# Token transposes moved between the slices of the modulation product, with scale and shift applied in place

## The edit

The 24 transpose jobs move from behind the columns to between the slices: group 0 after slice 3, group 1 after slice 4, group 2 after slice 6. Their evictions become plain copies, and the gain and shift are applied afterwards, in place in `hT`: VectorE takes five of the eight blocks of latent tokens and ScalarE three, GpSimd takes the context tokens. The first input product waits for these block by block. The bias is added by TensorE, as a product with a single row of ones that opens each group's sums; `mod_rows` becomes a copy, and for the first group ScalarE makes half of it. The columns are made with the transpose form of the matmul. Token rows are loaded after the slices as 2, 2, 3 and 3 blocks instead of five pairs.

```diff
@@ -139,7 +139,7 @@
         colA1, colB1 = at(o + .1875, KT, 2), at(o + .25, KT, 2)
         colA2, colB2 = at(o + .3125, KT), at(o + .34375, KT)
         ssq, rstd = at(o + .375, 16), at(o + .4375, 16)
-        epst = at(o + .5, 1)
+        epst, bias_one = at(o + .5, 1), at(o + .515625, 2)
         ropet, cacc, kn = at(149, NT, P), at(131, 2, L), at(51, TA, KVH, HD)
         ktmp, qtmp = at(56, TA, KVH, HD), [at(59, QH, HD), at(61, QH, HD)]
         sqc, lstd = at(141, 2, 2, 512), [at(141, 512), at(145, 512)]
@@ -163,6 +163,7 @@
         s_pads, s_cs = sem("s_pads"), sem("s_cs")
         s_slice, s_modrow, s_cols, s_colv = sem("s_slice"), sem("s_modrow"), sem("s_cols"), sem("s_colv")
         s_gates = sem("s_gates")
+        s_modA, s_modD, s_modC, s_row2 = sem("s_modA"), sem("s_modD"), sem("s_modC"), sem("s_row2")
         s_ssq, s_std, s_rstd, s_xn = sem("s_ssq"), sem("s_std"), sem("s_rstd"), sem("s_xn")
         s_pj, s_pja, s_pjd = sem("s_pj"), sem("s_pja"), sem("s_pjd")
         s_tap, s_tapt, s_tapv, s_col, s_gain, s_rope = (sem("s_" + n) for n in ("tap", "tapt", "tapv", "col", "gain", "rope"))
@@ -240,21 +241,16 @@
                 kind, i, j, e = jobs[n]
                 if e != me:
                     continue
-                if n == 0 or n == 1:
-                    eng.wait_ge(s_colv, 2)
                 eng.wait_ge(s_pj, n + 1)
                 b = jbank(n)
                 done = s_pja if e == "A" else s_pjd
                 if kind == "xT":
                     a0, na = GROUPS[i]
-                    w = 1 if i == 0 else 0
                     dst, src = hT[:, j, a0 * P:(a0 + na) * P], b[:, 0:na * P]
                     if e == "A":
-                        nc.scalar.activation(dst, src, ACT.Identity, bias=colB1[:, j, w:w + 1],
-                                             scale=colA1[:, j, w:w + 1]).then_inc(done, 1)
+                        nc.scalar.activation(dst, src, ACT.Copy).then_inc(done, 1)
                     else:
-                        nc.vector.tensor_scalar(dst, src, colA1[:, j, w:w + 1], colB1[:, j, w:w + 1],
-                                                ALU.mult, ALU.add).then_inc(done, 1)
+                        nc.vector.tensor_copy(dst, src).then_inc(done, 1)
                     continue
                 if kind == "gg":
                     if n >= 28:
@@ -286,6 +282,20 @@
                 else:
                     nc.vector.tensor_copy(dst, src).then_inc(done, 1)
 
+        MODULATED = {"D": (0, 2, 4, 6, 7), "A": (1, 3, 5)}
+
+        def modulated(eng, me):
+
+            eng.wait_ge(s_colv, 2)
+            eng.wait_ge(s_pja, evacuated(23, "A"))
+            eng.wait_ge(s_pjd, evacuated(23, "D"))
+            for k in MODULATED[me]:
+                v = hT[:, k, LC:]
+                if me == "A":
+                    nc.scalar.activation(v, v, ACT.Identity, bias=colB1[:, k, 0:1], scale=colA1[:, k, 0:1]).then_inc(s_modA, 1)
+                else:
+                    nc.vector.tensor_scalar(v, v, colA1[:, k, 0:1], colB1[:, k, 0:1], ALU.mult, ALU.add).then_inc(s_modD, 1)
+
         def bump(eng, s, ins, n):
 
             ins.then_inc(s, 1)
@@ -420,19 +430,19 @@
 
             def bias_in(g):
                 if g:
-                    sp.wait_ge(s_modrow, g)
-                sp.dma_start(modb[0:2, :], drow(mod_b[0:1, g * 2048:(g + 1) * 2048], 2)).then_inc(s_modb, 16)
+                    sp.wait_ge(s_slice, KT * (g - 1) + 1)
+                sp.dma_start(modb[0:1, :], mod_b[0:1, g * 2048:(g + 1) * 2048]).then_inc(s_modb, 16)
 
             def x_in(a):
                 src = ctx_in[0, a * P:(a + 1) * P, :] if a < NCT else x[0, (a - NCT) * P:(a - NCT + 1) * P, :]
                 sp.dma_start(xin[:, a, :], src).then_inc(s_x[a], 16)
 
             bias_in(0)
-            for s in range(5):
+            for s, rows in enumerate(((0, 1), (2, 3), (4, 5, 6), (7, 8, 9))):
                 slice_in(s)
-                x_in(2 * s)
-                x_in(2 * s + 1)
-            for s in range(5, 8):
+                for a in rows:
+                    x_in(a)
+            for s in range(4, 8):
                 slice_in(s)
             wv = w_in.rearrange("a (k p) n -> p (a k) n", p=P)
             sp.dma_start(wB[:, :, C_GV - C_AB:], wv[:, :, C_GV:C_Z]).then_inc(s_w12b, 16)
@@ -450,6 +460,7 @@
                 slice_in(s)
                 if s == 17:
                     bias_in(2)
+                    sp.wait_ge(s_modrow, 2)
                     sp.dma_start(gate_dram[0:1, :], modrow[0:1, 0:D]).then_inc(s_gates, 16)
             sp.wait_ge(s_slice, SLICES)
             sp.dma_start(w3, wv[:, :, C_Z:D_IN]).then_inc(s_w3, 16)
@@ -462,7 +473,14 @@
         def _(pool):
             nc.gpsimd.memset(eps_h[:, 0:1], EPS)
             nc.gpsimd.memset(eps_h[:, 1:2], 64 * EPS)
+            nc.gpsimd.memset(bias_one, 1.0)
             nc.gpsimd.memset(epst, EPS).then_inc(s_pads, 1)
+            pool.wait_ge(s_colv, 2)
+            pool.wait_ge(s_pja, evacuated(23, "A"))
+            pool.wait_ge(s_pjd, evacuated(23, "D"))
+            for k in range(KT):
+                v = hT[:, k, 0:LC]
+                nc.gpsimd.tensor_scalar(v, v, colA1[:, k, 1:2], colB1[:, k, 1:2], ALU.mult, ALU.add).then_inc(s_modC, 1)
             pool.wait_ge(s_tapt, 1)
             for v in (cvg[:, :, 0:15], cvg[:, :, 15 + L:30 + L]):
                 nc.gpsimd.memset(v, 0.0)
@@ -507,6 +525,8 @@
             act.wait_ge(s_pads, 1)
             nc.scalar.activation(cS, cT, ACT.Silu).then_inc(s_cs, 1)
             for a in range(TA):
+                if a == 6:
+                    evac_jobs(act, "A", 0, 8)
                 act.wait_ge(s_x[a], 16)
                 if a:
                     act.wait_ge(s_ssq, a)
@@ -523,7 +543,13 @@
                 act.wait_ge(s_sc, SW * (m + 1))
                 nc.scalar.activation(qkvT[:, m, 0:1284], sacc, ACT.Silu).then_inc(s_silu, 1)
 
-            evac_jobs(act, "A", 0, J_QKV)
+            evac_jobs(act, "A", 8, 24)
+            act.wait_ge(s_slice, KT)
+            for j in range(2, 4):
+                last = nc.scalar.activation(modrow[0:2, j * 512:(j + 1) * 512], psum[32 * j:32 * j + 2, 0, :], ACT.Copy)
+            last.then_inc(s_row2, 1)
+            modulated(act, "A")
+            evac_jobs(act, "A", 24, J_QKV)
             for m in range(6):
                 n = J_QKV + 3 * m
                 evac_jobs(act, "A", n, n + 2)
@@ -574,15 +600,12 @@
         def _(dve):
             def mod_rows(g):
                 dve.wait_ge(s_slice, 8 * (g + 1))
-                dve.wait_ge(s_modb, 16 * (g + 1))
                 if g:
                     dve.wait_ge(s_cols, g)
                 if g == 2:
                     dve.wait_ge(s_gates, 16)
-                for j in range(4):
-                    last = nc.vector.tensor_tensor(modrow[0:2, j * 512:(j + 1) * 512],
-                                                   psum[32 * j:32 * j + 2, g, :],
-                                                   modb[0:2, j * 512:(j + 1) * 512], ALU.add)
+                for j in range(4 if g else 2):
+                    last = nc.vector.tensor_copy(modrow[0:2, j * 512:(j + 1) * 512], psum[32 * j:32 * j + 2, g, :])
                 last.then_inc(s_modrow, 1)
 
             def mod_cols(g):
@@ -606,10 +629,10 @@
                 dve.wait_ge(s_rstd, g + 1)
                 for a in range(a0, a0 + na):
                     nc.vector.tensor_scalar(xin[:, a, :], xin[:, a, :], rstd[:, a:a + 1], None, ALU.mult).then_inc(s_xn, 1)
+                evac_jobs(dve, "D", KT * g, KT * (g + 1))
             mod_rows(0)
             mod_cols(0)
-            dve.wait_ge(s_colv, 2)
-            evac_jobs(dve, "D", 0, 24)
+            modulated(dve, "D")
             dve.wait_ge(s_tapt, 1)
             nc.vector.tensor_copy(dwT, psum[:, 3, 64:64 + 2 * CW].rearrange("p (m j) -> p m j", m=2))
             nc.vector.tensor_copy(gwT, psum[:, 3, 128:128 + 6 * SW].rearrange("p (m j) -> p m j", m=6)).then_inc(s_tapv, 1)
@@ -737,11 +760,16 @@
         def _(pe):
             def mod_slice(s):
                 g, kt = divmod(s, KT)
+                if kt == 0:
+                    pe.wait_ge(s_modb, 16 * (g + 1))
+                    for j in range(4):
+                        nc.tensor.matmul(psum[32 * j:32 * j + 2, g, :], bias_one[0:1], modb[0:1, j * 512:(j + 1) * 512],
+                                         start=True, stop=False)
                 pe.wait_ge(s_ring[s % 3], 16 * (s // 3 + 1))
                 for j in range(4):
                     last = nc.tensor.matmul(psum[32 * j:32 * j + 2, g, :], cS[:, :, kt],
                                             ring[:, s % 3, j * 512:(j + 1) * 512],
-                                            start=kt == 0, stop=kt == KT - 1)
+                                            start=False, stop=kt == KT - 1)
                 last.then_inc(s_slice, 1)
 
             def mod_columns(g):
@@ -749,6 +777,8 @@
                 pe.wait_ge(s_modrow, g + 1)
                 if g:
```

(44 more changed lines are left out.)

## The computation

```python
mod_l = silu(c) @ mod_w + mod_b            # one row of 6 x 1024, for latent tokens
mod_c = silu(c_ctx) @ mod_w + mod_b        # the same for context tokens
sh1, sc1, g1, sh2, sc2, g2 = split(mod)    # of each row
h_l = rms_norm(x, norm1_g) * (1 + sc1_l) + sh1_l
h_c = rms_norm(ctx, norm1_g) * (1 + sc1_c) + sh1_c
proj = h @ w_in                            # 2320 columns: three parallel groups of heads
...                                        # convolution, DeltaNet, attention, w_out, mixture of experts
```

## The kernel as it stood

| | before |
|---|---|
| time, median of 3 runs | 1688.54 us (1687.23 to 1689.17) |
| span of the profiled execution | 1683.0 us |
| TensorE matmul busy over the span | 1407.7 us (84%) |
| VectorE busy over the span | 731.0 us (43%) |
| ScalarE busy over the span | 375.2 us (22%) |
| GpSimd busy over the span | 396.5 us (24%) |

### One profiled run, no edit

One profiled execution on the slowest core, in us unless ns is written; L12 is line 12 of the kernel. 1 busy time (PEld: TensorE's weight loads), 2 busy tenths in 40 slices (PEclk: granted clock), 3 DMA queues, 4 the chain that ended last, 5 costly groups with the idle time before them and its releaser, 6 DMA issues. The chain is left out here.

```text
span 1683.0 us, 23065 instructions
## 1 busy us (share of the span) xinstructions
PE 1407.7 (84%) x9280; PEld 754.7 (45%) x9280; DVE 731.0 (43%) x1108; ACT 375.2 (22%) x743; POOL 396.5 (24%) x430
## 2 busy tenths in 40 slices
PE   3999999998999895779889985399984898998970
PEld 0634457466454443436779433233331343343330
DVE  2258565854556654944748636311100111111117
ACT  3201112123443444613522112011100011010103
POOL 0000001442656756823557000000000000000005
PEclk9899999998999998989979997699997999999995
DMA  9633300005950000235120403999999989999947
GB/s 364 242 125 129 109 0 0 1 1 184 349 173 1 0 1 10 55 109 57 16 102 4 163 0 117 420 424 428 425 429 428 426 350 413 426 429 427 427 191 299
DMA packets 111140, 347.27 MB, mean 206 GB/s; under 512 B 41870, under 2 KB 74797, under 8 KB 94900
## 3 DMA queue, kind: packets, MB, share of 16 engines
q1 hardware_dynamic: 91850, 309.61, 46.9%
q0 software_dynamic: 6112, 22.02, 3.4%
q10 hardware_dynamic: 13072, 14.16, 2.7%
HBM read 290.98 MB, written 54.80 MB: 205 GB/s over the span
## 5 line engine op out<-in xcount | busy, mean ns | idle before, releaser
L2729 PE MATMUL psum<-arena 128*32 128x512 f32 (+2 forms) x2256 | 456.9, 619 | 64.7 <-DMA arena<-in_expert_w_up 23.8
L2729 PEld LDWEIGHTS psum<-arena 128*32 128x32 f32 (+2 forms) x2256 | 165.3, 135 | 326.0 <-issue 323.2
L804 PE MATMUL psum<-arena 128*128 128x512 f32 (+1 forms) x416 | 166.2, 556 | 1.0 <-DVE arena L256 1.0
L899 POOL TENSOR_TENSOR arena<-arena 128x512 f32<-128x512 f32 x112 | 145.3, 1320 | 90.7 <-DVE arena L917 67.3
L2661 DVE TENSOR_TENSOR arena<-arena,psum 128x512 f32<-128x512 f32 x21 | 14.4, 687 | 334.1 <-PE psum L2729 334.1
L2569 POOL DMA_INDIRECT arena<-normed_rows,arena x22 | 20.8, 944 | 540.9 <-PE psum L2720 484.1
L381 DVE TENSOR_REDUCE q_hl<-psum 128x1 fp32r<-128x1280 f32 x64 | 94.6, 1478 | 73.2 <-PE psum L373 73.2
L804 PEld LDWEIGHTS psum<-arena 128*128 128x128 f32 x416 | 78.7, 193 | 88.1 <-issue 80.2
L966 ACT ACTIVATE arena<-psum 128x512 f32<-128x512 f32 x160 | 86.8, 598 | 79.3 <-PE psum L1013 79.2
L2672 DVE SCALAR_TENSOR_TENSOR small<-psum,small,arena 128x512 f32<-128x512 f32 x42 | 29.6, 746 | 137.3 <-PE psum L2729 137.3
L811 PE MATMUL psum<-arena 128*128 128x512 f32 (+1 forms) x256 | 84.8, 487 | 0.0
(11 more groups left out here) (395 smaller groups left out, 1869.3 us busy)
## 6 DMA issues: line engine op xcount, KB each, us to landing
arena<-in_expert_w_gate SPq DMA_DIRECT2D x34, 2048.0 KB, 34.2
arena<-in_expert_w_up SPq DMA_DIRECT2D x34, 2048.0 KB, 29.5
arena<-in_expert_w_down SPq DMA_DIRECT2D x34, 2048.0 KB, 32.8
expert_out<-small SPq DMA_DIRECT2D x1, 28672.0 KB, 87.0
arena<-in_mod_w SPq DMA_DIRECT2D x24, 1024.0 KB, 5.8
expert_out<-small ACTq DMA_DIRECT2D x21, 512.0 KB, 10.2
arena<-in_w_in SPq DMA_DIRECT2D x2, 3072.0 KB, 11.0
arena<-in_x SPq DMA_DIRECT2D x8, 512.0 KB, 13.9
```

The lines of the kernel that those rows point to most:

```text
L804: last = nc.tensor.matmul(b[:, 0:nt], w[:, k, i * P:(i + 1) * P], hT[:, k, t0:t0 + nt], **flags)
L899: nc.gpsimd.tensor_tensor(acc[:, p % 2, b], acc[:, p % 2, b], pT[:, order2(p, j, b) % 8], ALU.add).then_inc(s2_add, 1)
L2729: last = nc.tensor.matmul(psum[c:c + m, bank, :], lhs[:, k, c:c + m], w.rearrange("p (k f) -> p k f", k=n)[:, k, cols], start=k == 0, stop ...
```

## Measured

Run time went down by 0.98%.

The changed kernel takes 1672.40 us (median of 4 runs, 1667.76 to 1673.17) against 1688.56 us: a ratio of 0.9902, 95% interval 0.9889 to 0.9915, or 16.2 us less. The profiled execution spans 1665.9 us against 1683.0.

What follows compares the result with a forecast made beforehand. TensorE's order of work was taken to set the pace. 14.9 us removed, less 4 for late slices, 1 for scale and shift and 1 for clock, gave about 10 us: 1678.5 us, range 1673.5 to 1683.0.

Steps and rivals of the forecast that it cites:

- the form of the columns: First set of modulation columns, after the last slice: transposes take 4.3 us instead of 6.98, saving 2.7 us.
- the 14.9 us that it had removed: Before the first input product: 10.81 us of taps and transposes, 1.4 of bias add, 2.7 of columns leave TensorE's path.
- the sum: The forecast's net gain: 14.9 - 4 - 1 - 1 = about 9 to 10 us, given as 10.
- 10.81 us of transposes: Taps and 80 token transposes before the first input product, moved between slices whose loads end near 39 regardless: 10.81 us saved.
- carries to the end: From the first input product on TensorE stays busy, so the net gain of 10 us was expected to reach the end.
- bias step: After the last slice, VectorE's 2.78 us bias add becomes copies shared by two engines, about half, saving 1.4 us.
- the low clock: Products starting at the columns' granted clock of 0.50 would lose some 2 us more; half counted, 1 us.
- Slice 8: In the modulation product, TensorE meets the slices late: its end near 44 instead of 40.2, costing 4 us.
- evictions and normalisations: Among the slices: ten second-group evictions of 1.06 us and four normalisations of 0.75 us before third-group transposes delay TensorE.
- ring of waits: Strongest slower case: evictions, normalisations and slices wait on each other, last slice 15 us later, about 1693 us; slower chance 0.04.
- in-place scale and shift: Before the first input product: it waits for parts of 0.75 to 1.06 us apiece on two engines, costing about 1 us.

## Afterwards

### Why the prediction missed its range

The forecast was faster by about 10 us, at 1678.5 us, in a range down to 1673.5. The kernel took 1672.4 us, 16.2 us less than before. The direction held; the size of the main terms did not.

**The main cause is the form of the columns.** With nothing changed but the two-row modulation columns, made by transposes instead of matmuls with the identity, the kernel takes 1670.7 us, 16.4 us less than before: as much as the whole change. Taken out of the changed kernel, the same form costs less, 7.5 us (a gain of 8.7 instead of 16.2 us), since the parts overlap as told below. The prediction gave this part 2.7 of the 14.9 us that it had removed, through two faults.

1. It estimated one set of columns at 32 x 0.135 = 4.3 us. The 32 records of the kernel before belong to 16 float32 matmuls, which leave two records each; as transposes there are 16 records, which at the same rate make 2.2 us, and they took 1.25 us. The set went from 6.98 to 1.25 us, 5.7 us instead of 2.7. The form alone brought 5.2 of them (1.78 us in the kernel before, at a clock of 0.54); the rest is the clock, which was still up when the changed kernel came to the set. The Trainium skill, TensorE: Matmul & The Clock Gate, section Terms, says that the transpose mode is four times faster for FP32; the trace agrees nearly where the clock is 1.00, with 3.96 us against 1.04 us for the same eight blocks of 128, a factor of 3.8.
2. It counted the first set alone. The same function also makes the columns of the second and third group, at 153 and 222 us of the old trace, in a stretch in which TensorE is never idle and every microsecond counts. Each went from 3.96 to 1.04 us, and the products behind each took 1.70 us less since the granted clock no longer fell there (from 1.00 to 0.72 and to 0.58 before, 1.00 after): 2 x 4.62 = 9.2 us that the sum lacked. So it isn't true either that the change touches only the first 70 us or so, as the text ahead of the prediction has it.

**The moved transposes gave their head start, and half of it was lost.** The sum held that 10.81 us of transposes leave the path and that this carries to the end. They did leave it: the first input product starts 15.8 us earlier (last slice 2.7 us later, bias step 1.4 us less, columns 5.7 us less, taps and transposes 11.4 us less). The step that failed is "carries to the end". Behind the first product TensorE needs the second group's bias row and slice 9, issued behind 4 MB of input weights that are not needed for another seven products; slice 9 could not start until 61.0 us. Until the third product 8.8 of the 15.8 us were gone: 2.3 us in the first product (clock at 0.50 until about 52 us), 5.0 us before the second, 1.5 us in the second (clock at 0.50 again behind the wait). Of the 5.0 us, 1.0 is the price at full clock of the bias product, which opens the second and the third group and which the sum put at nothing; 2.6 are idle and the rest is the low clock.

Runs bear this out. With the moved transposes but slow columns the kernel gains 8.7 us; the columns alone gain 16.4; the two add up to 25.1, and together they give 16.2. With slow columns in the first set only, the changed kernel is no slower (1669.4 us), so the 4.3 us by which the fast first set brings the first product forward were worth nothing past the wait. With the bias row and three slices loaded ahead of the weights the changed kernel takes 1662.9 us, a gain of 24.2, nearly the sum.

**The smaller terms.** Slice 8 ended 2.7 us later than before; 4 was forecast. The evictions and normalisations did hold TensorE up as described, by 0.5 and 4.0 us, but the feared ring of waits, 15 us, did not come. The bias step saved the 1.4 us that it was given. The in-place scale and shift was given 1 us for blocks that come late; no such wait shows. The first product's weight loads follow each other evenly, 0.85 us apart until 51.9 us and 0.43 us apart from 52.4 on, so its 2.3 us more are the clock's. The forecast had put 1 us on the low clock, half of an estimate that it did not work out from a row. The sum made 8.9 us, rounded up to 10, and two errors in it partly cancel: 12.2 us too little for the columns (3.0 + 9.2), and 7.8 too much for what carries (8.8 + 1.0 lost behind the first product's start, against 2 put there). With the late slices 1.3 us better than assumed and the taps and transposes 0.6 us better, 8.9 + 12.2 - 7.8 + 1.3 + 0.6 = 15.2, against 15.3 in the traces at the last qkv product. That the forecast came as near as 6 us is the luck of errors that cancel.

What stays open: the last qkv product ends 15.3 us earlier in the trace, and the span is 17.1 us shorter; the difference arises in later stages that the change does not touch, and one profiled execution of each kernel can't say more.

### What to carry to other kernels

Look up every call of a changed function and price each in its own stretch: here two calls in a stretch where TensorE never idles brought 9.2 us, and in the changed kernel the one that looked critical brought nothing measurable. When work leaves the path, list what the next engine step needs and when it lands; a wait that had slack before ends the gain, and the order of the loads may then matter as much as the change. Where TensorE is the limit, a transpose made as a float32 matmul with the identity is worth trying in the transpose form, also when it yields only two columns.

### What the hardware showed that was not expected

- A stretch of nothing but two-column float32 matmuls (3.96 us) was followed by a fall of the granted clock from 1.00 to 0.72 and 1.70 us more in the products behind it; 1.04 us of two-column transposes was not. With this form alone exchanged, the products behind both sets took 1.70 us less.
- The 128x128 token transposes raise the clock: in the kernel before, TensorE did nothing else from 51.5 us on, and the windows show the clock go from 0.50 to 1.00.

```profile
54.00:55.00 1.00, 1.00 (x7) 1.00 (x6) 0.56 (x2) 0.71 (x2) 0.00 (x0) 0.50 1.15 374
55.00:56.00 1.00, 1.00 (x10) 1.00 (x8) 0.54 (x1) 0.55 (x2) 0.00 (x0) 0.84 1.18 420
56.00:58.00 2.00, 2.00 (x21) 2.00 (x20) 1.67 (x3) 1.81 (x3) 0.00 (x0) 1.00 1.00 410
```

The Trainium skill, TensorE: Matmul & The Clock Gate, section Part 4: PE-mode transpose, says, beside times for bf16, that the full clock doesn't engage for the transpose mode; this trace of float32 transposes differs, and the measurement decides.

- The in-place passes, side by side, took longer than the nearest passes of the kernel before: five on VectorE took 4.60 us (0.92 each, against 0.75 for a normalisation, which has one operand less), three on ScalarE 3.50 us, eight quarter-size ones on GpSimd 6.55 us (0.55 to 1.08 each). What slowed them is not shown. The products of the latent tokens depend on the first two, but the even weight loads of the first product show no wait for them.
